# Delta-net outputs of both chunks of a row tile issued together, alternating by head, in the slot of the second chunk

## The chip, the cores and the metric

The kernel runs on one core of one Trainium2 chip. The metric is the device time of one execution in microseconds. Three runs of the kernel before took 1503.10, 1504.05 and 1508.19 us; the median is 1504.05 us.

## The reference, cut to what matters

The program is one layer of a streaming encoder: a projection, three groups of attention heads side by side, a gate and an output projection. The change touches only the third group, a gated delta rule ("delta-net") with 4 heads of width 64. Its tokens are cut into chunks of 64; the state `s` (64x64 per head) is carried from chunk to chunk:

```python
qk = jnp.einsum('nbhid,nbhjd->nbhij', q, k) * decay
def step(s, xs):
    u_i, w_i, qk_i, qd_i, kd_i, gl_i = xs
    v_new = u_i - jnp.einsum('bhik,bhkv->bhiv', w_i, s)
    o_i = jnp.einsum('bhik,bhkv->bhiv', qd_i, s) + jnp.einsum('bhij,bhjv->bhiv', qk_i, v_new)
    s = s * gl_i[..., None, None] + jnp.einsum('bhik,bhiv->bhkv', kd_i, v_new)
    return s, o_i
```

The term `qk_i v_new` of `o_i` is what the kernel calls the *outputs* of a chunk. It needs the chunk's new values, and nothing of the next chunk needs it.

## The kernel before

The layer is computed in stages one behind the other: `rows_and_conv`, `delta_net`, `window_attention`, `stick_breaking`, `output`. Between two stages all engines meet. The change lies in `delta_net`, from about 345 to 912 us of the profile.

A *row tile* is 128 token rows, that is two chunks: chunk `c = 2m` lies on partitions 0 to 63, chunk `c = 2m + 1` on partitions 64 to 127. There are 17 row tiles (`TILES`). The stage runs 18 rounds. In round `m` TensorE prepares tile `m` (decay, key-query products, and the inverse of a triangular matrix, built up over five *levels*), and carries the state through the two chunks of tile `m - 1`, whose inverse is ready. The last round has only the second of these.

The order on TensorE is written out by hand, in the loop at L1142. Each call of `invert(l, ...)` is one level: a batch of side products, `turn_x` (two transposes, L1063), `level_y` (8 small matmuls, L1071), the calls of its first list, a batch of three side products, `level_x` (8 small matmuls, L1082), the calls of its second list. The *side products* (`SideProjection.products`, L817) are the 128x128 matmuls of the projection for the other head groups. They have nothing to do with the delta rule, and are dealt out in fixed numbers (`POINTS`) between the small steps; a unit of them is 336, 384 or 224 columns wide (`SBLOCKS`), and all units have to be done by the end of the stage.

The calls for tile `m - 1`, `c = 2(m - 1)`, are spread over the levels thus: `read_state(c)` ahead of level 1, `new_values(c)` and `update_state(c)` in level 1; `read_state(c + 1)`, `outputs(c)` and `new_values(c + 1)` in level 2; `update_state(c + 1)` and `outputs(c + 1)` in level 3. Each small f32 matmul stands in the trace as two records, so 4 matmuls are 8 records.

What each of these computes, and where it writes in PSUM:

- `read_state` (L1098): 8 matmuls, queries and keys times the state, into `b_s`. Head `h` is read from partition half `h % 2` and written to block `h % 2` of `b_s`, in the partitions of its chunk.
- `new_values` (L1112): 4 matmuls into the first half of `b_vn`, in the partitions of the chunk. They wait (`r_ready`) for the four instructions of `residual` on VectorE (L1312), which wait for `read_state`.
- `update_state` (L1121): 4 matmuls, the state's increment, read from the chunk's partition half and written to the two halves by turns.
- `outputs` (L1129): 4 matmuls that read `qk` and `vn` from the partition half of the chunk and write the second half of `b_vn` on the same partitions. `b_vn` has one block of 512 f32 per partition; `b_s` and `b_two` have two.

On VectorE the order is written out as well (L1346): in level 2 it copies `level_y`'s result (`keep_y`, L1282), then computes `residual(c + 1)`, then subtracts `level_x`'s result (`level_sub`, L1300), then scales the new values (`values(c + 1)`, L1321). `finish` (L1331), after level 4's copy, puts the two terms of `o_i` together.

The semaphore `o_ready` counts finished `outputs`. It is waited for in `products` (L1266, before `qk` of two tiles ago is overwritten), in `values` (L1320, before `vn` is overwritten) and in `finish` (L1333).

Of the kernel before, what the change touches and what calls it, by code (L numbers as in the profile page):

```python
# [95 lines left out]
def stream_layer(nc, io):  # L96
    top = ExitStack()
    with top:
# [780 lines left out]
        def delta_net(cx, side, begun):  # L879
# [6 lines left out]
            with ExitStack() as st:  # L886
# [10 lines left out]
                tg, dec, at, xt0, xc, rr, vn, oo, osq = (carve(4, CH) for _ in range(9))  # L897
                atl = carve(LEVELS, 4, CH)
                qk, xt, kd, vr = (carve(2, 4, CH) for _ in range(4))
# [18 lines left out]
                b_vn = pb("b_vn", [P, 2, 4, HD], st)  # L918
# [10 lines left out]
                part = lambda b: slice(b * CH, (b + 1) * CH)  # L929
# [22 lines left out]
                with nc.Block() as block:  # L952
# [72 lines left out]
                    def _(pe):  # L1025
# [59 lines left out]
                        def read_state(c):  # L1085

                            m, at0 = c // 2, (c % 2) * CH
                            if c:
                                pe.wait_ge(state_ready, 2 * c)
                            if c >= 2 and c % 2 == 0:  # L1090
                                pe.wait_ge(o_part, 2 * m)
                                pe.wait_ge(ot_kept, m)
                            tok = part(c % 2)
                            for h in range(4):
                                half = slice((h % 2) * CH, (h % 2) * CH + CH)
                                for a in range(2):
                                    o = a * 2 * HD + (h // 2) * HD
                                    last = pe.matmul(b_s[at0:at0 + CH, h % 2, o:o + HD], qk_ring[half, m % 3, 2 * a + h // 2, tok],  # L1098
                                                     state(c)[half, h // 2], start=True, stop=True)
                            last.then_inc(ks_ready, 1)  # L1100

                        def new_values(c):
                            m, at0 = c // 2, (c % 2) * CH
                            pe.wait_ge(r_ready, 4 * c + 4)
                            pe.wait_ge(x_new, NL * (m + 1))
                            if c:
                                pe.wait_ge(vn_kept, c)
                            if m and c == 2 * m:
                                pe.wait_ge(o_sum, m)
                            half = slice(at0, at0 + CH)  # L1110
                            for h in range(4):
                                last = pe.matmul(b_vn[half, 0, h], xt[half, m % 2, h], rr[half, h], start=True, stop=True)  # L1112
                            last.then_inc(vn_ready, 1)
# [8 lines left out]
                                                 start=True, stop=True)  # L1122
                            last.then_inc(ds_ready, 1)

                        def outputs(c):
                            m, half = c // 2, part(c % 2)
                            pe.wait_ge(vn_kept, c + 1)
                            for h in range(4):
                                last = pe.matmul(b_vn[half, 1, h], qk[half, m % 2, h], vn[half, h], start=True, stop=True)  # L1129
                            last.then_inc(o_ready, 1)  # L1130

                        def outputs_transposed(m):
# [9 lines left out]
                        for m in range(TILES + 1):  # L1142
                            new, old = m < TILES, m > 0
                            c = 2 * (m - 1)

                            def invert(l, after_y=(), after_x=()):
                                beside(m, 2 * l)
                                if new:
                                    turn_x(m, l)
                                    level_y(m, l)  # L1150
                                if old:
                                    for work in after_y:
                                        work()
                                beside(m, 2 * l + 1)
                                if new:
                                    level_x(m, l)
                                if old:
                                    for work in after_x:
                                        work()

                            if m == 0:
                                beside(m, 0)
                            if new:
                                decay(m)
                                kq(m)
                            if m:
                                beside(m, 0)
                            if new:
                                rows(m)
                            if old:  # L1170
                                read_state(c)
                            beside(m, 1)
                            invert(1, [lambda: new_values(c)], [lambda: update_state(c)])
                            invert(2, [lambda: read_state(c + 1), lambda: outputs(c)], [lambda: new_values(c + 1)])
                            invert(3, [lambda: update_state(c + 1)], [lambda: outputs(c + 1)])
                            invert(4)
                            invert(5)
                            beside(m, 12)
                            if old:
                                outputs_transposed(m - 1)  # L1180
# [72 lines left out]
                    def _(dve):  # L1253
                        flat = lambda ap: ap.rearrange("p h i -> p (h i)")

                        def products(m):

                            dve.wait_ge(kq_ready, m + 1)
                            dve.wait_ge(dec_done, 4 * m + 4)
                            if m:  # L1260
                                dve.wait_ge(level, LEVELS * m)
                            for h in range(4):
                                dve.scalar_tensor_tensor(out=at[:, h, :], in0=b_kq[:, h % 2, h // 2, 1], scalar=cx["beta"][:, m, h:h + 1],  # L1263
                                                         in1=dec[:, h, :], op0=ALU.mult, op1=ALU.mult).then_inc(at_ready, 1)
                            if m >= 2:
                                dve.wait_ge(o_ready, 2 * (m - 1))  # L1266
                            dve.tensor_tensor(by_bank(qk[:, m % 2]), b_kq[:, :, :, 0, :], by_bank(dec[:, :, :]), ALU.mult).then_inc(qk_ready, 1)
                            dve.wait_ge(v_kept, m + 1)
                            if m >= 2:
                                dve.wait_ge(ds_ready, 2 * (m - 1))  # L1270
                            dve.tensor_tensor(kd[:, m % 2], b_dr[:, 0:2, :].rearrange("p a (b v) -> p (a b) v", b=2),
                                              cx["ekd"][:, m, :].unsqueeze(2).to_broadcast([P, 4, HD]), ALU.mult).then_inc(rows_kept, 1)
# [42 lines left out]
                        def values(c):  # L1315
                            m, at0 = c // 2, (c % 2) * CH
                            half = slice(at0, at0 + CH)
                            dve.wait_ge(vn_ready, c + 1)
                            if c >= 2:
                                dve.wait_ge(o_ready, c - 1)  # L1320
                            dve.tensor_tensor(vn[half], b_vn[half, 0], cx["beta"][half, m, :].unsqueeze(2).to_broadcast([CH, 4, HD]),  # L1321
                                              ALU.mult).then_inc(vn_kept, 1)

# [6 lines left out]

                        def finish(m):  # L1331

                            dve.wait_ge(o_ready, 2 * m + 2)  # L1333
                            if m:
                                dve.wait_ge(ot_ready, m)
                            for b in range(2):
                                dve.tensor_tensor(oo[:, b::2, :], b_s[:, b, 0:2 * HD].rearrange("p (a v) -> p a v", a=2),
                                                  cx["eg"][:, m, b::2].unsqueeze(2).to_broadcast([P, 2, HD]), ALU.mult).then_inc(o_part, 1)
                            dve.wait_ge(o_part, 2 * m + 2)
                            dve.tensor_tensor(oo[:, :, :], oo[:, :, :], b_vn[:, 1], ALU.add).then_inc(o_sum, 1)  # L1340
                            dve.wait_ge(o_sum, m + 1)
                            dve.tensor_tensor(osq[:, :, :], oo[:, :, :], oo[:, :, :], ALU.mult).then_inc(o_squared, 1)
                            dve.wait_ge(o_squared, m + 1)
                            dve.tensor_reduce(oss[:, :], osq[:, :, :], AX.X, ALU.add).then_inc(o_rss, 1)

                        for m in range(TILES + 1):  # L1346
                            new, old = m < TILES, m > 0
                            c = 2 * (m - 1)
                            if new:
                                products(m)  # L1350
# [1003 lines left out]
```

## Time and profile before

| what | value |
| --- | --- |
| median of three runs | 1504.05 us |
| span of the profiled execution | 1503.7 us |
| TensorE busy, whole span | 1418.9 us, 94% |
| VectorE busy, whole span | 790.0 us, 53% |
| ScalarE busy, whole span | 636.8 us, 42% |
| `delta_net`, first to last TensorE work | about 345 to 908 us |
| `outputs` (L1129), records in the span | 272, that is 17 tiles x 2 chunks x 4 heads x 2 |

The page gives no time for the profiled execution besides its span, which lies 0.35 us below the median and inside the three runs. A busy TensorE is not TensorE at its peak: records of small matmuls overlap, each lasts some 0.22 us while the next starts a few hundredths later, and what a step takes is read from the start of its first record to the start of the first record of the step that follows.

### The profile page before, as it was taken

Reading aid. Unit: us, or ns where it says so; the run is one execution under the profiler, and the core shown is the slowest. Engines: PE = TensorE matmul, PEld = TensorE weight load, DVE = VectorE, ACT = ScalarE, POOL = GpSimd, SP = SyncE. Lnnn points to the kernel's source line nnn. Section 1 sums busy time; section 2 is a strip of 40 time slices with the busy share of each in tenths; the row PEclk is TensorE's granted clock in tenths of the full one; section 3 lists DMA queues with packets and bytes.
Section 4 is the critical chain, followed back from the end, with each engine's and each line's share of the span. In section 5 each row is a group of like instructions: output and inputs, shape, how many; then the busy total and the mean of one; then the engine's idle time right before and its main releaser. Section 6 shows DMA issues by size and latency. Waiting matters only on the chain. (4 is left out here: it accounts for less than half of the span.)

```text
span 1503.7 us, 32493 instructions
## 1 busy us (share of the span) xinstructions
PE 1418.9 (94%) x13360; PEld 1189.7 (79%) x13360; DVE 790.0 (53%) x1504; ACT 636.8 (42%) x1441; POOL 376.0 (25%) x366
## 2 busy tenths in 40 slices
PE   6999999879999999999999997998998999799996
PEld 5999998868888888888888884664665766687785
DVE  5665666413334333334533325885888886545442
ACT  4454555411112212112211115884665666655551
POOL 0022223222122132222332103550002000055553
PEclk9999999989999999999999998998999999999998
DMA  8644526394443245432145616134100003566651
GB/s 242 183 130 142 157 88 173 110 204 124 130 134 97 70 115 145 129 95 72 51 121 162 178 47 184 61 115 121 44 15 1 15 28 94 159 175 189 202 168 63
DMA packets 203334, 177.93 MB, mean 118 GB/s; under 512 B 30131, under 2 KB 188984, under 8 KB 203192
## 3 DMA queue, kind: packets, MB, share of 16 engines
q1 hardware_dynamic: 154489, 118.42, 27.0%
q0 software_dynamic: 28256, 46.35, 11.0%
q10 hardware_dynamic: 20446, 11.14, 3.0%
q8 instruction: 104, 1.70, 0.5%
q14 instruction: 39, 0.31, 0.1%
HBM read 107.79 MB, written 65.59 MB: 115 GB/s over the span
## 5 line engine op out<-in xcount | busy, mean ns | idle before, releaser
L817 PE MATMUL acc<-side_rows,side_w 128*128 128x384 f32 (+2 forms) x2448 | 458.0, 335 | 15.8 <-ACT side_stage L836 7.8
L817 PEld LDWEIGHTS acc<-side_rows,side_w 128*128 128x128 f32 x2448 | 393.4, 191 | 33.2 <-ACT side_stage L836 7.9
L2047 DVE TENSOR_TENSOR_SCAN prod<-keepb,prod 128x512 f32<-128x512 f32 (+4 forms) x184 | 203.3, 1146 | 52.4 <-ACT keepb L1973 44.5
L709 PE MATMUL acc<-side_rows,side_w 128*128 128x384 f32 (+1 forms) x864 | 149.3, 330 | 0.0
L1282 DVE COPY base<-b_two 128x256 f32<-128x256 f32 x85 | 36.1, 424 | 214.0 <-PE b_two L1071 214.0
L709 PEld LDWEIGHTS acc<-side_rows,side_w 128*128 128x128 f32 x864 | 142.4, 188 | 1.9
L836 ACT ACTIVATE side_stage<-acc 128x384 f32<-128x384 f32 (+2 forms) x102 | 46.8, 461 | 210.9 <-PE acc L817 188.7
L2172 PE MATMUL b_y<-whi,mhi 128*128 128x512 f32 x272 | 108.0, 397 | 8.8 <-DVE wlo L2256 7.6
L1991 ACT ACTIVATE wt<-b_w 128x512 f32<-128x512 f32 (+5 forms) x188 | 88.1, 522 | 58.6 <-PE b_w L1905 58.4
L2172 PE MATMUL b_y<-wlo,mhi 128*128 128x512 f32 x272 | 106.6, 392 | 0.0
L2172 PE MATMUL b_y<-whi,mlo 128*128 128x512 f32 x272 | 106.4, 391 | 0.0
L1905 PE MATMUL b_w<-cf,prod 128*128 128x128 f32 (+1 forms) x624 | 88.1, 281 | 8.4 <-ACT wt L1991 5.6
L1973 ACT ACTIVATE keepb<-b_z 128x1024 f32<-128x1024 f32 (+4 forms) x92 | 79.6, 890 | 38.5 <-PE b_z L1882 19.0
L1187 ACT ACTIVATE base<-b_dr 128x256 f32<-128x256 f32 x85 | 32.5, 383 | 145.7 <-PE b_dr L1063 145.7
L1905 PEld LDWEIGHTS b_w<-cf,prod 128*128 128x128 f32 (+1 forms) x624 | 67.5, 143 | 32.6 <-issue 24.7
L1001 POOL TENSOR_TENSOR base<-base,cf 128x256 f32<-128x256 f32 x102 | 72.4, 744 | 79.4 <-DVE base L1263 79.4
L1882 PE MATMUL b_z<-reg 64*128 64x512 f32 (+3 forms) x360 | 86.8, 585 | 1.3 <-PEq L2296 1.3
L1010 POOL TENSOR_TENSOR base<-base,ors 128x256 f32<-128x256 f32 x17 | 10.4, 610 | 308.3 <-ACT ors L1236 308.3
L1920 PE MATMUL b_o<-wt,vrow 128*64 128x128 f32 x1224 | 77.9, 277 | 6.5 <-DVE reg L2057 6.5
L1920 PEld LDWEIGHTS b_o<-wt,vrow 128*64 128x64 f32 x1224 | 65.9, 137 | 15.0 <-issue 13.8
L695 PE MATMUL acc_v<-wv_hi,side_rows 128*128 128x392 f32 x272 | 74.8, 346 | 2.5 <-DVE side_rows L541 1.7
L2239 DVE TENSOR_TENSOR mlo<-mixed,mhi 128x1024 fp32r<-128x1024 f32 x15 | 43.8, 2922 | 56.8 <-ACT mhi L2201 56.8
(249 smaller groups left out, 2314.3 us busy)
## 6 DMA issues: line engine op xcount, KB each, us to landing
side_rows<-hs_scratch POOLq DMA_DIRECT2D x16, 1536.0 KB, 10.3
hs_scratch<-side_rows SPq DMA_DIRECT2D x34, 512.0 KB, 4.7
side_rows<-hs_scratch POOLq DMA_DIRECT2D x6, 1344.0 KB, 10.7
base<-in_x_prompt SPq DMA_DIRECT2D x15, 512.0 KB
mixed<-mix_scratch SPq DMA_DIRECT2D x15, 512.0 KB, 6.7
gates<-sz_scratch SPq DMA_DIRECT2D x15, 512.0 KB, 8.0
xres<-in_x_prompt SPq DMA_DIRECT2D x15, 512.0 KB
out_y_prompt<-yy POOLq DMA_DIRECT2D x15, 512.0 KB, 6.6
```

Of the source, the lines that this page charges most:

```text
L695: last = pe.matmul(acc_v[:, 0:RV], h_[:, s, k, part], w_[:, k, :], start=(k == 0 and p == 0), stop=(k == KT - 1 and p == 2))
L709: last = pe.matmul(acc[:, u % 2, 0:w], side.w[:, c, w_, k, :], h_[:, b % 2, k, 0:w], start=(k == 0 and p == 0), stop=(k == KT - 1 and p == 2))
L817: last = pe.matmul(self.acc[:, n % 2, 0:width], w[:, w_part, k, :], rows[:, row_part, k, 0:width], start=(k == 0 and i == 0), stop=(k == K ...
L836: act.activation(self.stage[:, n % 2, 0:width], self.acc[:, n % 2, 0:width], ACT.Copy).then_inc(self.staged, 1)
L1001: pool.tensor_tensor(atl[:, l], at[:, :, :], wide(lvl(l), 4), ALU.mult).then_inc(level, 1)
L1882: last = pe.matmul(b_z[0:R, s % 2, hh, 0:nk], reg[half, QS + a, q0:q0 + R], reg[half, KS + a, k0:k0 + nk], start=True, stop=not masks, ski ...
L1905: last = pe.transpose(b_w[0:kn, hh, t, 0:R], prod[0:R, hh, c0 + at:c0 + at + kn], ident[0:R, 0:R])
L1920: last = pe.matmul(b_o[hh * CH:hh * CH + CH, rowno[s] % 2, 0:R], v, wt[part, s % 4, hh, t, 0:R], start=(first and t == 0), stop=(last_ and ...
L1973: act.activation(keepb[0:R, s % 2, :, 0:nk], b_z[0:R, s % 2, :, 0:nk], ACT.Sigmoid, scale=-SCALE).then_inc(keep_ready, 1)
L1991: keep_weights(act, s - TURN, hh, lambda o, i: act.activation(o, i, ACT.Copy))
L2047: dve.tensor_tensor_scan(prod[0:R, hh, c0:c0 + nk][:, ::-1], kv, kv, prod[0:R, hh, c0 + nk:c0 + nk + 1], ALU.mult, ALU.bypass).then_inc(pr ...
L2172: last = pe.matmul(b_y[:, s, cols], m_[:, s, k, :], w_[:, k, cols], start=(k == 0 and p == 0), stop=(k == KT - 1 and p == 2))
```

## The change

`outputs` is called once per row tile in place of once per chunk. It waits for the new values of both chunks and issues 8 matmuls: for each head first the one of chunk `2m` (partitions 0 to 63), then the one of chunk `2m + 1` (partitions 64 to 127). Its place is the one where `outputs(c + 1)` stood, behind `level_x` of level 3; `outputs(c)` is gone from behind `read_state(c + 1)` in level 2. `o_ready` now counts tiles, and its waits are rewritten for that.

```diff
-                        def outputs(c):
-                            m, half = c // 2, part(c % 2)
-                            pe.wait_ge(vn_kept, c + 1)
+                        def outputs(m):
+
+                            pe.wait_ge(vn_kept, 2 * m + 2)
                             for h in range(4):
-                                last = pe.matmul(b_vn[half, 1, h], qk[half, m % 2, h], vn[half, h], start=True, stop=True)
+                                for half in (part(0), part(1)):
+                                    last = pe.matmul(b_vn[half, 1, h], qk[half, m % 2, h], vn[half, h], start=True, stop=True)
                             last.then_inc(o_ready, 1)
...
-                            invert(2, [lambda: read_state(c + 1), lambda: outputs(c)], [lambda: new_values(c + 1)])
-                            invert(3, [lambda: update_state(c + 1)], [lambda: outputs(c + 1)])
+                            invert(2, [lambda: read_state(c + 1)], [lambda: new_values(c + 1)])
+                            invert(3, [lambda: update_state(c + 1)], [lambda: outputs(m - 1)])
...
                             if m >= 2:
-                                dve.wait_ge(o_ready, 2 * (m - 1))
+                                dve.wait_ge(o_ready, m - 1)
...
-                            if c >= 2:
-                                dve.wait_ge(o_ready, c - 1)
+                            if m:
+                                dve.wait_ge(o_ready, m)
...
-                            dve.wait_ge(o_ready, 2 * m + 2)
+                            dve.wait_ge(o_ready, m + 1)
```

## Rows read from the trace of the kernel before

**Rows 1.** The page of the profile: the span.

```profile
span 1503.7 us, 32493 instructions
```

**Rows 2.** Busy time by stretch, one row tile each; columns as the head says.

```profile
core 0: us, PE busy (x) PEld busy (x) DVE busy (x) ACT busy (x) POOL busy (x), PEclk, DMA share, GB/s
464.90:505.00 40.10, 37.73 (x402) 33.25 (x401) 17.82 (x43) 11.52 (x24) 7.68 (x11) 0.91 0.43 109
539.60:574.30 34.70, 34.70 (x405) 30.81 (x403) 12.19 (x39) 6.57 (x18) 7.66 (x11) 1.00 0.45 124
```

**Rows 3.** Who waited for whom, TensorE, 345 to 912 us.

```profile
engine line waited for: us in total, times, longest us
PE b_s L1121 <- DVE base L1321: 2.7, 3, 1.6
PE b_two L1082 <- ACT base L1187: 0.8, 2, 0.5
```

**Rows 4.** Timeline of TensorE, first state read of the tile at 562 us.

```profile
start us, us, engine line op out<-in xcount [idle before <-releaser]
562.58 0.73 PE L1098 MATMUL b_s<-cx_S,qk_ring 64*64 64x64 f32 x16
563.24 5.08 PE L817 MATMUL acc<-side_rows,side_w 128*128 128x384 f32 x27
```

**Rows 5.** Timeline of TensorE, second state read and new values, same tile.

```profile
573.45 0.51 PE L1098 MATMUL b_s<-cx_S,qk_ring 64*64 64x64 f32 x11
573.91 0.22 PE L1098 MATMUL b_s<-cx_S,qk_ring 64*64 64x64 f32 x1
573.96 0.45 PE L1129 MATMUL b_vn<-base 64*64 64x64 f32 x5
574.35 0.79 PE L817 MATMUL acc<-side_rows,side_w 128*128 128x384 f32 x3
575.06 0.46 PE L1082 MATMUL b_two<-base 64*64 64x64 f32 x16
575.36 0.63 PE L1112 MATMUL b_vn<-base 64*64 64x64 f32 x8
```

**Rows 6.** Timeline of VectorE, same stretch.

```profile
573.68 0.42 DVE L1282 COPY base<-b_two 128x256 f32<-128x256 f32 x1 [2.32 <-PE b_two L1071]
574.17 0.90 DVE L1312 SCALAR_TENSOR_TENSOR base<-b_s,cx_neg_eg,base 64x64 f32<-64x64 f32 x4
```

**Rows 7.** Timeline of VectorE and TensorE, a tile with 336-column side products.

```profile
606.39 0.90 DVE L1312 SCALAR_TENSOR_TENSOR base<-b_s,cx_neg_eg,base 64x64 f32<-64x64 f32 x4
607.53 0.63 PE L1112 MATMUL b_vn<-base 64*64 64x64 f32 x8
```

**Rows 8.** The same two, a tile with 224-column side products.

```profile
706.77 0.91 DVE L1312 SCALAR_TENSOR_TENSOR base<-b_s,cx_neg_eg,base 64x64 f32<-64x64 f32 x4
707.78 0.63 PE L1112 MATMUL b_vn<-base 64*64 64x64 f32 x8
```

**Rows 9.** Timeline of VectorE and weight loads, last tile.

```profile
896.87 0.90 DVE L1312 SCALAR_TENSOR_TENSOR base<-b_s,cx_neg_eg,base 64x64 f32<-64x64 f32 x4 [2.47 <-PE b_s L1098]
897.83 0.54 PEld L1112 LDWEIGHTS b_vn<-base 64*64 64x64 f32 x8 [0.35 <-DVE base L1312]
```

**Rows 10.** Timeline of TensorE, third and fourth inversion level, tile at 562 us.

```profile
579.97 0.63 PE L1129 MATMUL b_vn<-base 64*64 64x64 f32 x8
580.53 2.11 PE L817 MATMUL acc<-side_rows,side_w 128*128 128x336 f32 x12
583.88 0.46 PE L1082 MATMUL b_two<-base 64*64 64x64 f32 x16
584.28 2.12 PE L817 MATMUL acc<-side_rows,side_w 128*128 128x336 f32 x12
```

**Rows 11.** Timeline of TensorE, end of the stage.

```profile
907.76 0.38 PE L1135 MATMUL b_s<-cf,base 128*128 128x128 f32 x2
911.98 0.58 PE L1513 MATMUL b_sc<-cb 128*128 128x256 bf16 x2 [3.83 <-PEq L2296]
```

## The prediction, made before the change was run

> **What bounds the kernel now.** I read the page first for the span of the profiled execution, 1503.7 us [rows 1]. Both the removed and the added step run in the delta-net stage, so the second view is busy time by stretch, one row tile each. In the tile from 539.60 to 574.30 us TensorE is busy all 34.70 us at full granted clock; VectorE is busy 12.19, ScalarE 6.57 and GpSimd 7.66 us [rows 2]. The third view, who waited for whom, gives TensorE's two largest waits inside the stage: 2.7 us on VectorE's scaled new values in 3 places, and 0.8 us on a copy by ScalarE in 2 [rows 3]. So TensorE bounds the stage, and what is taken from its queue is taken from the time, until a wait takes the place of the work. The end of the stage follows TensorE too: its last instruction starts at 907.76, and the next stage's first at 911.98, after a meeting of all engines [rows 11]; a stage that ends earlier on TensorE brings the next one forward by as much. Such gains are therefore to be counted tile by tile, 17 times.
>
> **What is removed: the first chunk's outputs, level 2.** In the tile shown, `read_state(c + 1)` starts at 573.45 and the side products behind `outputs(c)` at 574.35, 0.90 us for both [rows 5]. The same 16 records of `read_state` without outputs behind them take 563.24 - 562.58 = 0.66 us to the side products [rows 4]. So the four matmuls of `outputs(c)` cost 0.24 us there, far less than by themselves, because they begin while the state read is still running (its last record starts at 573.91, and by 573.96 the outputs' last five are under way). A second way to the same: a lone series goes on 0.17 us after its last start (the five outputs from 573.96, one per 0.055 us as their neighbours, end their starts at 574.18; side products at 574.35), so the state read alone would be over 573.91 + 0.17 - 573.45 = 0.63 us after its start, and the outputs cost 0.27. I take 0.24 and keep 0.27 for the range.
>
> **What keeps part of it.** After the three side products and `level_x` comes `new_values(c + 1)`, which waits for `residual(c + 1)` on VectorE. The residual starts at 574.17 and ends at 575.07 [rows 6]; `new_values` starts at 575.36, 0.29 us later [rows 5]. How near can it come? In the last tile it did wait: residual over at 896.87 + 0.90 = 897.77, weight load at 897.83 [rows 9], so 0.06 us is the least. The residual itself does not move: it starts 0.07 us after VectorE's copy of `level_y`, over at 573.68 + 0.42 = 574.10 [rows 6], and right after the state read's last record (573.91, some 0.22 us long by its row), and the change touches neither. So by tile:
>
> - 384 columns, 11 tiles: room 0.29 - 0.06 = 0.23, gain min(0.24, 0.23) = 0.23 us;
> - 336 columns, 3 tiles: residual over at 606.39 + 0.90 = 607.29, `new_values` at 607.53 [rows 7], room and gain 0.18 us;
> - 224 columns, 2 tiles: 706.77 + 0.91 = 707.68 against 707.78 [rows 8], gain 0.04 us;
> - the last tile waits already [rows 9], gain 0.
>
> Sum: 11 x 0.23 + 3 x 0.18 + 2 x 0.04 = 3.15 us. Behind a `new_values` that waits there stand only side products and level 3 on TensorE, and VectorE's next work is `level_x`'s difference, which `level_x` (moved forward with the rest) brings no later. `level_x` itself needs `level_y`'s copy, over at 574.10, and starts at 575.06 [rows 5, 6], so 0.24 us less does not make it wait.
>
> **What is added: twice the matmuls in the slot of level 3.** Now `outputs(c + 1)` takes 580.53 - 579.97 = 0.56 us for 8 records [rows 10], all in one quadrant of the array, one row half and one column half. After, 16 records alternate between two quadrants that share neither rows nor columns. The trace of before has no such pair, so I bound it. From below: `level_x`, 16 records over all four quadrants, takes 584.28 - 583.88 = 0.40 us [rows 10], which would be 0.16 us less than now. From above: the two chunks one after the other, 2 x 0.56 = 1.12 us, 0.56 us more. The nearest row is the lone state read: 16 records, 8 for each of two quadrants with different rows, 0.66 us [rows 4], in pairs of matmuls where the change alternates singly. An alternation twice as fine should lose less at its ends; I take 0.62 us, 0.06 more than now: 17 x 0.06 = 1.0 us lost, with 17 x (-0.16) = -2.7 and 17 x 0.56 = +9.5 us as ends.
>
> A reason to keep the upper end is in the code: in `read_state` and `level_x` the index that picks the row half also picks the block of 512 in PSUM, while both halves of the pair write the one block of `b_vn`, on different partitions. The Trainium skill warns of exactly this: in TensorEngine Tiling (Array Packing), Gotcha 1: PSUM Pressure, row tiles are said to write to different banks and not to be able to access one bank at the same time. No row here shows that case. By the rule the pair would be two series, 1.12 us. In PSUM — Partial Sum Buffer, PSUM bank collisions raise a hardware error, the collision it reports as measured is in one bank and one group of 32 partitions; by that the halves of the pair do not meet, and 0.62 stands.
>
> **What is moved or rewritten.** The first chunk's outputs come a level later. `finish` reads them only after level 4's copy, when the second chunk's were due anyway; VectorE does not stop there before, save in the last tile. The overwriting of `vn` and `qk` waits for outputs of an earlier round in both kernels. No DMA moves, and one semaphore wait per tile goes. I cost all this at nothing; if `finish` came late, level 4's subtraction would wait behind it, by the pair's 0.06 us at most.
>
> **Sum.** -3.15 + 1.0 = -2.1 us, 1501.6 against the profile's 1503.7. The median of the runs is 0.35 us higher, so 1504.05 - 2.1 = 1501.9; I say 1502.0.
>
> **Rivals.**
>
> - *The two halves cannot write one block of PSUM together.* The pair runs as two series, 1.12 us in place of 0.56: +9.5 - 3.15 = +6.4 us, 1510.4. It makes the kernel slower from the point where the pair takes over 0.56 + 3.15/17 = 0.75 us. For it: every alternation of row halves that I read in this stage goes to different blocks. Against: the partitions differ, and the outputs of chunk `c` overlap freely with a state read in the other column half [rows 5].
> - *The pair is as dense as `level_x` and the residual does not hold it.* 16 tiles x 0.27 + 17 x 0.16 = 4.3 + 2.7 = 7.0 us: 1497.0. For it: both ends rest on rows. Against: each quadrant has 8 records where `level_x` gives it 4, and the residual's end is plain in rows 6 and 9.
> - *The gain is not there.* `residual` is late by as much as it is early now, or `outputs(c)` was free: 0 to +1.0 us, 1504 to 1505.
> - *The clock.* One tile, 464.90 to 505.00, takes 40.10 us in place of 34.70, with 2.37 us of idle time and a granted clock of 0.91 [rows 2]. If other timing took that dip away, some 5.4 - 2.4 = 3.0 us more would be gained: 1499.0. TensorE was idle there for VectorE, which the change leaves as it is.
>
> **Chances.** Forecast 0.60; two series 0.14; dense and not held 0.16; no gain 0.06; clock 0.04. A difference under 0.3%, 4.5 us, can't be told from none. The forecast and the missing gain lie inside it: 0.66 the same. Dense and clock: 0.20 faster. Two series: 0.14 slower. The forecast's own range is 1499.6 to 1503.4; to leave out no more than 2 in 10, I give 1498.6 to 1506.5.
>
> **What would show it.** In the trace after: side products start 0.63 to 0.66 us after the second state read; `new_values(c + 1)` starts about 0.06 us after the residual's end in the wide tiles, with waits of TensorE on L1312 of a few hundredths; the 16 records of outputs take 0.56 to 0.66 us, starts alternating. The prediction is wrong if the pair takes over 0.75 us, if the residual ends elsewhere than 1.62 us after the state read's start, or if TensorE's freed time turns up as a wait elsewhere in the round.

## The result, and the profile after

The kernel after takes 1499.62 us (median of 16 runs, 1497.79 to 1507.11) against 1504.08 us of the kernel before (16 runs beside them). The ratio is 0.9972, with a 95% interval of 0.9961 to 0.9982, that is 2.7 to 5.9 us less. The forecast was 1502.0 us in a range of 1498.6 to 1506.5, and most likely a difference below 0.3%; the measured one is 0.28%. The profiled execution has a span of 1497.6 us and is the run of 1499.25 us: a run is 1.65 us longer than its span.

The same tile as in [rows 5], timeline of TensorE in the kernel after (start, length, engine, line, operation, count of records, idle time before):

```profile
570.70 0.68 PE L1098 MATMUL b_s<-cx_S,qk_ring 64*64 64x64 f32 x16
571.31 0.79 PE L817 MATMUL acc<-side_rows,side_w 128*128 128x384 f32 x3
572.02 0.46 PE L1082 MATMUL b_two<-base 64*64 64x64 f32 x16
572.37 0.68 PE L1112 MATMUL b_vn<-base 64*64 64x64 f32 x8
572.98 2.29 PE L817 MATMUL acc<-side_rows,side_w 128*128 128x384 f32 x12
...
576.71 0.46 PE L1082 MATMUL b_two<-base 64*64 64x64 f32 x16
576.99 0.65 PE L1130 MATMUL b_vn<-base 64*64 64x64 f32 x16
577.56 0.73 PE L817 MATMUL acc<-side_rows,side_w 128*128 128x336 f32 x3
```

And VectorE beside it:

```profile
570.93 0.42 DVE L1283 COPY base<-b_two 128x256 f32<-128x256 f32 x1 [2.32 <-PE b_two L1071]
571.41 0.90 DVE L1313 SCALAR_TENSOR_TENSOR base<-b_s,cx_neg_eg,base 64x64 f32<-64x64 f32 x4
```

Three things are to be seen. The side products start 571.31 - 570.70 = 0.61 us after the second state read, 0.29 us sooner than the 0.90 of [rows 5]. The residual still ends 571.41 + 0.90 - 570.70 = 1.61 us after that start (1.62 before), and `new_values` follows it by 0.06 us, at 1.67 in place of 1.91. The 16 records of the pair take 577.56 - 576.99 = 0.57 us, where 8 took 0.56 [rows 10].

The new wait hardly stands in the list of TensorE's waits, for the records of `level_x` last past the start of `new_values` (572.02 + 0.46 = 572.48 against 572.37). Only the last tile's shows, in the third line (345 to 908 us of the kernel after: us in total, times, longest):

```profile
PE b_s L1121 <- DVE base L1322: 2.6, 3, 1.6
PE b_two L1082 <- ACT base L1188: 0.8, 2, 0.5
PE b_vn L1112 <- DVE base L1313: 0.3, 1, 0.3
```

A tile with 224 columns shows it plainly, by the start of `new_values` 704.25 - 703.70 = 0.55 us after `level_x`, where the same tile of the kernel before had 707.78 [rows 8] - 707.48 = 0.30. The kernel after, and behind it `level_x` of the kernel before:

```profile
702.57 0.68 PE L1098 MATMUL b_s<-cx_S,qk_ring 64*64 64x64 f32 x16
703.18 0.59 PE L817 MATMUL acc<-side_rows,side_w 128*128 128x224 f32 x3
703.70 0.46 PE L1082 MATMUL b_two<-base 64*64 64x64 f32 x16
704.25 0.68 PE L1112 MATMUL b_vn<-base 64*64 64x64 f32 x8
704.85 0.37 PE L817 MATMUL acc<-side_rows,side_w 128*128 128x224 f32 x1
```

```profile
707.48 0.46 PE L1082 MATMUL b_two<-base 64*64 64x64 f32 x16
```

**Where the 6.1 us between the two profiles lie.** Measured from each tile's second state read to the next tile's, in both traces: the wide tiles are 0.18 to 0.22 us shorter, the 336-column tiles 0.12 to 0.13, the two narrow ones 0.01 each. There are 16 such stretches. The 14 that the clock leaves alone give 2.2 us; with 0.2 for each of the two that it disturbs (next) it is 2.6 us by TensorE's queue, and the part from the last tile to the next stage changes by less than 0.05. The two disturbed stretches give 2.9 us more. The rest lies outside the changed code: the stage's first tile comes 1.27 us later in the kernel after, and the stages behind it take 1.91 us less. Neither need be the change's: in the three profiles of the kernel after (two of them below) the part ahead of that point took 362.16, 360.70 and 363.55 us, and the stages behind 589.81, 592.58 and 589.20 us.

The disturbed stretch begins with a wait of 1.58 us that both kernels have. The kernel before behind it:

```profile
498.33 0.69 PE L1121 MATMUL b_s<-base 64*64 64x64 f32 x8 [1.58 <-DVE base L1321]
498.95 4.21 PE L817 MATMUL acc<-side_rows,side_w 128*128 128x384 f32 x12
```

and the kernel after:

```profile
498.87 0.45 PE L1121 MATMUL b_s<-base 64*64 64x64 f32 x8 [1.58 <-DVE base L1322]
499.24 2.35 PE L817 MATMUL acc<-side_rows,side_w 128*128 128x384 f32 x12
```

The same 12 side products take 4.21 us in the one and 2.35 in the other. In the kernel before the clock fell to 1.2 GHz behind this wait (a granted clock of 0.50, the share of full speed, over these 4.21 us); in the profiled execution of the kernel after it stayed at 2.4. In the busy times by stretch, the granted clock (the column behind the busy times) was 0.93 over the whole tile before, and 1.00 after; the first fence is the kernel before, its second line the 4.21 us:

```profile
464.16:504.01 39.85, 37.48 (x413) 33.00 (x406) 17.83 (x43) 11.71 (x25) 7.68 (x11) 0.93 0.43 105
498.95:503.16 4.21, 4.21 (x15) 4.11 (x14) 0.47 (x2) 0.00 (x0) 0.00 (x0) 0.50 0.95 244
```

```profile
464.90:502.04 37.14, 34.77 (x413) 30.55 (x406) 17.84 (x43) 11.31 (x25) 7.67 (x11) 1.00 0.42 104
```

So the queue's part, 2.6 us, is less than the measured 4.2, and the question for the runs was whether the queue gives more than the tiles show, or the clock gives the rest.

### The profile page after: what moved, and what is told of

Its sections match the earlier page's. It is cut to its first block and busy times, and to the rows that moved or that the text cites. A ratio compares the mean times of both kernels' runs of the same rounds, so it can differ in the third digit from the quotient of the medians.

```text
span 1497.6 us, 32493 instructions
## 1 busy us (share of the span) xinstructions
PE 1413.1 (94%) x13360; PEld 1185.1 (79%) x13360; DVE 790.8 (53%) x1504; ACT 636.4 (42%) x1441; POOL 375.8 (25%) x366
```

## The experiments

**The kernel before again.** No edit.

> The kernel before, unchanged, for a second profile and for the noise. Theory A (part of the measured 4.2 us is the clock: the dip that follows TensorE's wait of 1.58 us at 498 us comes in some executions of the kernel before and not in others): ratio 1.000; if this profile is without the dip, the stretch between the second state reads of that tile and the next is 37.1 to 37.4 us and not 39.85, and all other tiles are as before. Theory B (all 4.2 us are TensorE's queue, the dip belongs to the kernel before): 39.85 again.

Ratio 1.0002 [0.9994, 1.0011]. The stretch of the disturbed tile took 38.92 us; without the dip, the stretch at the lower clock, it would be 37.14 + 0.20 = 37.34. So the dip came again, with 1.6 us in place of 2.9. It is no fixed price of the kernel, and neither theory's number was met exactly.

```profile
462.98:501.90 38.92, 36.55 (x414) 32.33 (x406) 17.85 (x43) 11.31 (x25) 7.68 (x11) 0.96 0.44 106
```

**Only the first term.** From the second row tile on, this kernel leaves out the first chunk's outputs; the edit is against the kernel before.

```diff
-  invert(2, [lambda: read_state(c + 1), lambda: outputs(c)], [lambda: new_values(c + 1)])
+  invert(2, [lambda: read_state(c + 1)] + ([lambda: outputs(c)] if c == 0 else []), [lambda: new_values(c + 1)])
```

(`o_ready` counts the second chunk's outputs only, once per tile, as in the kernel after.)

> The kernel before without the outputs of the first chunk from the second tile on (that part of the result is left out, the rest is as before). It gives the first term by itself. Theory A: new values start 1.68 us after the second state read in every tile, as in the kernel after, TensorE's queue gains 11 x 0.23 + 3 x 0.18 + 2 x 0.05 = 3.2 us, 0.3 us more than the kernel after, which pays 17 x 0.02 us for its pair; ratio 0.997 to 0.998 by the queue alone, down to 0.995 if the dip is gone too. Theory B (the pairing itself brings time, beyond what leaves level 2): slower than the kernel after by 1 us or more, ratio 0.998 to 1.000.

Ratio 0.9983 [0.9972, 0.9995]: 2.6 us less than before. By the number alone this lies in the range of theory B and not of theory A. The profile decides for A: the second `new_values` start 1.68 us after the state read in 15 tiles (1.73 in the last), as in the kernel after, and the tiles from the second on are as long as there to within 0.05 us, but for the dip.

```profile
571.59 0.68 PE L1098 MATMUL b_s<-cx_S,qk_ring 64*64 64x64 f32 x16
573.27 0.68 PE L1112 MATMUL b_vn<-base 64*64 64x64 f32 x8
```

Its profile has a dip of 1.5 us at 499 us. Without it, the stretch from the first tile's second state read to the next stage's first matmul would be 547.30 - 1.5 = 545.8 us, against 545.63 in the kernel after, whose profile has none. So what the change gains all comes from level 2, and the pair costs next to nothing.

**The pair one chunk after the other.**

```diff
-  for h in range(4):
-      for half in (part(0), part(1)):
+  for half in (part(0), part(1)):
+      for h in range(4):
```

> The kernel after with its 8 matmuls of outputs chunk by chunk: four of the first, then four of the second. Theory A (the matmuls of a quadrant start some five records ahead of their turn, as the outputs did behind the state read): 16 records take 0.73 us to the side products in place of 0.58, 17 x 0.15 = 2.6 us more than the kernel after. Theory C (alternating is all that makes them overlap): 1.12 us, 9.2 us more than the kernel after, ratio about 1.003 to before. Theory D (order does not matter): 0.58 us, as after.

Ratio 1.0010 [1.0000, 1.0020]: slower than before by 1.5 us, with an interval that just reaches no difference. The pair takes 580.66 - 579.81 = 0.85 us:

```profile
579.53 0.46 PE L1082 MATMUL b_two<-base 64*64 64x64 f32 x16
579.81 0.91 PE L1130 MATMUL b_vn<-base 64*64 64x64 f32 x16
580.66 1.04 PE L817 MATMUL acc<-side_rows,side_w 128*128 128x336 f32 x5
```

No theory had this size. Behind a series in another quadrant a second series of 8 records costs 0.29 us, just what the first outputs cost behind the state read (0.90 - 0.61). 17 x (0.85 - 0.57) = 4.8 us more than the kernel after turns its 2.6 us of gain into a loss of 2.2 (the same stretch to the next stage is 550.11 us, 4.5 more than in the kernel after): the order by head carries the change. Without it, moving the outputs would have lost on TensorE's queue.

**The wait for the residual taken away.**

```diff
-  POINTS = [8, 5] + [4, 1] * 5 + [4]
+  POINTS = [8, 5] + [4, 1] + [3, 2] + [4, 1] * 3 + [4]
```

> The kernel after with one portion of three side products moved, in level 2, from ahead of the transposes to between level_y and level_x (4 and 1 become 3 and 2). It takes away the wait of the second new values for the residual. Theory A (the residual's end holds back the rest of the gain): the new values start about 0.5 us after the residual's end without a wait, and 11 x 0.06 + 3 x 0.12 + 2 x 0.26 + 0.28 = 1.8 us are gained on the kernel after, ratio to before 0.996. Theory E (the wait comes back elsewhere, at the transposes of level 3 or at level_x, for three side products fewer stand ahead of the transposes of level 2): no gain on the kernel after, and a wait of TensorE on L1301 or L1188 in the profile.

Ratio 0.9964 [0.9951, 0.9978]. Six side products now stand between, and `new_values` starts at 570.98, 0.54 us after the residual's end:

```profile
568.82 0.68 PE L1098 MATMUL b_s<-cx_S,qk_ring 64*64 64x64 f32 x16
569.44 1.31 PE L817 MATMUL acc<-side_rows,side_w 128*128 128x384 f32 x6
570.68 0.46 PE L1082 MATMUL b_two<-base 64*64 64x64 f32 x16
570.98 0.63 PE L1112 MATMUL b_vn<-base 64*64 64x64 f32 x8
571.54 2.29 PE L817 MATMUL acc<-side_rows,side_w 128*128 128x384 f32 x12
```

```profile
569.54 0.90 DVE L1313 SCALAR_TENSOR_TENSOR base<-b_s,cx_neg_eg,base 64x64 f32<-64x64 f32 x4
```

TensorE's list of waits has no L1112 left and nothing new in its place, and the stretch to the next stage is 543.70 us, 1.9 less than in the kernel after, where 1.8 were expected. The run shows one thing more: `new_values` now takes 571.54 - 570.98 = 0.56 us to the next side products, as in the kernel before, where it took 572.98 - 572.37 = 0.61 in the kernel after. A series that has to wait loses the lead of its first weight load, 0.05 us each time. The weight loads, first here and then in the kernel after, start 0.06 us ahead of the first matmul and together with it:

```profile
570.92 0.54 PEld L1112 LDWEIGHTS b_vn<-base 64*64 64x64 f32 x8
```

```profile
572.37 0.54 PEld L1112 LDWEIGHTS b_vn<-base 64*64 64x64 f32 x8
```

A wait is not the only way to lose that lead. In the last tile of this run `new_values` stands right behind the 128-row side products; it does not wait, and takes 891.12 - 890.52 = 0.60 us all the same:

```profile
890.52 0.68 PE L1112 MATMUL b_vn<-base 64*64 64x64 f32 x8
891.12 0.45 PE L817 MATMUL acc<-side_rows,side_w 128*128 128x384 f32 x1
```

**The kernel after again, twice.** No edit.

> The kernel after, unchanged, for a second profile and a second timing beside the others. Theory A (the queue gives 2.5 us, counted tile by tile in its first profile, and the rest of the first timing is the clock's and noise): ratio 0.997 to 0.9985, every second new values 1.68 us after its state read, the tile behind the wait of 1.58 us at 498 us with or without a dip. Theory B (the queue gives 4.2 us): 0.9972 again, and a place in the profile where the missing 1.7 us go, the same in both profiles.

> The kernel after, unchanged, timed a third time, since the first timing gave 0.9972 [0.9961, 0.9982] and the second 0.9981 [0.9973, 0.9990]. Theory A (the queue's 2.6 us are all): 0.9977 to 0.9988, nearer the second. Theory B (4.2 us): 0.9967 to 0.9977, nearer the first.

Ratios 0.9981 [0.9973, 0.9990] and 0.9970 [0.9959, 0.9981]. With the first timing, the three lie at 4.2, 2.9 and 4.5 us less than before, 3.9 in the mean. The second ratio lies in the range of theory A, the third in that of theory B, so the timings by themselves do not choose. The profiles do: the second `new_values` start as long after the state read in all three to 0.01 us, but for the one tile that begins in a dip, and the undisturbed stretches agree to 0.05; the stretch at 498 us had no dip in the first and the third and one of 38.56 - 37.14 = 1.4 us in the second, the one with the smaller gain, and no place shows where 1.7 us more of the queue would go:

```profile
463.43:501.99 38.56, 36.20 (x413) 31.74 (x406) 17.84 (x43) 11.71 (x25) 7.68 (x11) 0.96 0.44 109
```

**Both kernels without the wait at 498 us.** VectorE's splits of side weights go behind level 1's subtraction, where TensorE does not stand behind them.

```diff
-  split_beside(m, (0, 1, 2) if l == 1 else (2 * l,))      # in keep_y
+  split_beside(m, (0,) if l == 1 else (2 * l,))
...
-  split_beside(m, (2 * l + 1,))                           # in level_sub
+  split_beside(m, (1, 2, 3) if l == 1 else (2 * l + 1,))
```

> The kernel before with VectorE's splits of side weights of points 1 and 2 put behind level 1's subtraction in place of ahead of the first new values, so that TensorE does not wait 1.58 us at 498 us (nor 0.45 at 460 and 0.65 at 703). Theory A (the dip in the clock follows that wait): no dip at 500 us in the profile, 37.85 - 1.58 = about 35.8 us or less for that tile in place of 38.9 to 39.9, and with 2.7 us of waits and 0 to 2.7 us of dip gone a ratio of 0.9970 to 0.9982. Theory F (the dip is not tied to this wait): only the waits go, ratio 0.9982, and dips at 500 us in some profiles as before.

> The same move of VectorE's splits in the kernel after. Theory A: 2.5 us faster than the kernel before with the same move, since neither has the dip: ratio to before 0.9953 to 0.9965. Theory B: 4.2 us faster than that, ratio 0.9942 to 0.9954.

The ratios to the kernel before are 0.9980 [0.9971, 0.9990] and 0.9967 [0.9954, 0.9980]; the medians are 1501.43 and 1498.76 us, 2.7 us apart. TensorE's wait there is down from 1.58 to 0.45 us, and the granted clock of the stretch is 1.00 in both profiles. So they can be compared whole, from the first tile's second state read to the next stage's first matmul: 546.64 us (before, splits moved) and 543.98 (after, splits moved). TensorE's busy time in those stretches, granted clock behind it, first the kernel before with the splits moved, then the kernel after with them moved (the first line of each is the tile that was disturbed, the second the whole):

```profile
463.76:499.98 36.22, 34.97 (x414) 1.00 0.44 109
361.14:907.78 546.64, 539.74 (x6451) 1.00 0.39 108
```

```profile
461.54:497.55 36.01, 34.76 (x414) 1.00 0.44 109
359.48:903.46 543.98, 536.68 (x6451) 1.00 0.39 109
```

With the clock's dip out of both, the change is worth 2.66 us in its stage, as counted tile by tile, and not 4.2. The first ratio fits theory A and theory F alike; no dip came, as A has it, but with the wait there are profiles without a dip too, so that the dip hangs on this wait is likely and not shown. The second ratio lies above both theories' ranges, nearer to A; it is the stretches that tell 2.66 from 4.2, more than the medians of 11 and 5 runs. The move did not take away as much as expected: 0.45 us of the wait is left, and one wait came back, 0.83 us on VectorE's new state in the tile at 701 us.

**Two by two.**

```diff
-  for h in range(4):
-      for half in (part(0), part(1)):
+  for h, half in [(2 * a + h, part(b)) for a in range(2) for b in range(2) for h in range(2)]:
```

> The kernel after with its 8 matmuls of outputs alternating two by two (heads 0 and 1 of the first chunk, heads 0 and 1 of the second, then heads 2 and 3 of both), as the state read alternates. Theory G (what the pair costs beyond one chunk's 0.56 us is the lead of its first quadrant, two records at a time with single alternation): 0.61 us to the side products, as the lone state read in the kernel after, where single alternation takes 0.58. Theory H (the order of alternation does not matter as long as there is one): 0.58 us. The time is not told apart from the kernel after by one look (17 x 0.03 = 0.5 us).

Theory G held: the pair takes 576.79 - 576.18 = 0.61 us, and about as much in every tile but the last. (The one run took 1498.06 us, which tells nothing by itself.) So the finer the alternation the less its ends cost: 0.85 us in fours, 0.61 in twos, 0.57 to 0.58 singly.

```profile
576.18 0.68 PE L1129 MATMUL b_vn<-base 64*64 64x64 f32 x16
576.79 2.11 PE L817 MATMUL acc<-side_rows,side_w 128*128 128x336 f32 x12
```

**Both moves in the kernel after.** The splits behind the subtraction, and 3 and 2 portions in level 2.

> The kernel after with the splits moved and with the portion of side products moved in level 2 (4 and 1 become 3 and 2): a candidate for the fastest. If the two gains add: 1.8 us less than the kernel after with the splits alone, ratio to before 0.994 to 0.9955. If the wait comes back at level 1 or 2, no more than either alone, 0.9965.

1496.27 us, ratio 0.9947 [0.9933, 0.9961], the fastest of all and below both kernels. The stretch from the first tile's second state read to the next stage is 542.41 us, 1.57 us less than with the splits alone. 1.8 were expected; the wait on the new state is 1.2 us here, in place of 0.8:

```profile
362.56:904.97 542.41, 535.21 (x6454) 1.00 0.39 109
```

## Why the prediction came out as it did

- *What bounds the stage*: as read. Every gain on TensorE's queue was passed on to the next stage, and the runs without a dip show it to 0.1 us.
- *The price of the first outputs*: 0.24 us was taken, with 0.27 as the other end; it was 0.29 (0.90 - 0.61). The lone state read of [rows 4] is 0.05 us longer than the one in level 2, for it stands behind 128-row transposes and not behind small matmuls of the same kind (in the last tile, behind 128-row side products, the second one takes 0.66 us too). The nearest row was one with another neighbour ahead. The miss changed little, because of the next step.
- *What keeps part of the gain*: the mechanism was right, and so was the start of `new_values`. The residual's end at 1.62 us and 0.06 us to the matmul held to 0.02 us in all tiles but the last (1.67 us, as before), and the last tile gained nothing. The waits of a few hundredths that were to stand in the list do not, for the records of `level_x` cover them. What the step left out is that a waiting series is itself 0.05 us longer. [rows 9] came from such a tile, and its next side products stood at 898.43, 0.60 us after the start; I read only the start. So 3.15 us became about 2.45: in a wide tile 0.235 - 0.05 in place of 0.23, in a 336-column one 0.185 - 0.05, in a narrow one nothing.
- *The pair*: 0.62 us was taken, 0.57 to 0.58 came out. It also starts 0.02 us sooner behind `level_x` (576.99 - 576.71 = 0.28, before 0.30), so in place of 1.0 us lost over the 17 tiles nothing was. The reason given (finer alternation loses less) is what the two-by-two run shows; the term was too large by 0.04 to 0.05 us a tile.
- *The sum*: -2.1 us forecast; the terms as measured give -2.45, the tiles -2.6 (the difference is a hundredth per tile, which the rows don't resolve). The two errors, 0.7 us too much gain and 1.0 us too much loss, had opposite signs, and the pair's was the larger. That they nearly cancelled is luck; the measured 4.2 us holds more than either sum counts.
- *The rival of the two halves in one block* fell: 0.57 us, not 1.12, for two row halves that write different partitions of one block. The Trainium skill's TensorEngine Tiling (Array Packing), Gotcha 1: PSUM Pressure, says that different row tiles cannot access one bank at the same time, which was read as two series; the trace, with its 0.57, does not agree with it here, and the measurement decides. The Trainium skill's PSUM — Partial Sum Buffer, PSUM bank collisions raise a hardware error, reports its measured collision in one bank and one group of 32 partitions; the 0.57 agrees with that.
- *The clock*: I took the dip for a mark of one stretch that the change leaves as it is, and gave it 0.04. It is a matter of the execution: both kernels have the wait of 1.58 us, and behind it a dip of 2.9 and 1.6 us in two profiles of the kernel before, of 0, 1.4 and 0 in three of the kernel after. I also set the profile's span beside the median of the runs as if they were the same measure; with 1.65 us to be added (the kernel after's), the profiled execution was one of some 1505.35 us, an estimate, above the median, with a long dip in it.

What stays open: the three timings give 3.9 us in the mean, the queue 2.6. A dip that came less often or shorter in the kernel after would fill the gap (2.2 us in the mean of two profiles against 0.5 of three), and where the wait is shortened in both kernels the medians are 2.7 us apart. But five profiles don't settle how often the dip comes, and no run shows why the change should make it rarer. The runs' own clocks narrow the gap: over 81 runs of the kernel before the time is 1504.35 us in the mean at a mean granted clock of 0.9773, over 39 of the kernel after 1500.69 at 0.9781, and within each kernel a lower clock goes with a longer time. A straight line through both sets puts the kernels 3.1 us apart at the same clock, an estimate from these runs (2.6 to 3.6 us at 95%), which the queue's 2.66 just fits.

## What to carry to other kernels

Before counting a freed stretch of TensorE as gain, follow the next instruction that waits for another engine: here the chain state read, residual, new values took 1.68 us in every tile of the kernel after but the last (1.73), whether 224, 336 or 384 columns stood beside it, and a portion of independent work moved into it was worth 1.57 us, against 2.66 of the change itself. Small matmuls for different quadrants should alternate one by one; the same eight issued four and four cost 0.28 us a tile more, which was, on the queue, the difference between gain and loss. And compare two profiles tile by tile with the granted clock beside them: 2.9 of the 6.1 us between these two were the dip's.

## What the runs showed of the hardware

- Records of a later series can start between those of an earlier one that goes to other quadrants. In the kernel before, the first record of the outputs starts ahead of the state read's last ones (573.91 in [rows 5]), though the program issues it behind them:

```profile
573.74 0.27 PE L1129 MATMUL b_vn<-base 64*64 64x64 f32 x1
573.79 0.22 PE L1098 MATMUL b_s<-cx_S,qk_ring 64*64 64x64 f32 x2
```

- Eight records in one quadrant take 0.56 us to the side products; eight more in the diagonal quadrant add 0.01 to 0.02 alternating singly, 0.05 in twos, 0.29 in fours.
- A series of 8 records whose first weight load starts with its first matmul, and not 0.06 us ahead, takes 0.60 to 0.61 us in place of 0.56: behind a wait for a semaphore, and without one right behind 128-row matmuls.
- A wait of TensorE of 1.58 us was followed by a stretch at 1.2 GHz in some executions and not in others of the same kernel (1.4 us lost in one profile of the kernel after, none in two). Of the nine profiles of kernels with this wait four have the dip; the three where it was shortened to 0.45 us have none.
